# Joining the recurrence's groups of matrix products to 15 a chunk in the joint attention and recurrence stage, and planning the stage's order anew

## What was changed

The groups of a chunk are 15 in place of 20. "turn_bk" goes into "gram_k" (the new "key"), "ax" into "yt0", "out" into "s" (the new "so"), and the mean of squares "var" of chunk c into a group of chunk c + 2 ("yt1" for even chunks, "tf" for odd ones); only the last two chunks keep a group of their own for it. The products are the same, in other parts of the same PSUM banks, except that "var" of the odd chunks is now 8 corner products rather than one whole one of 256 columns; its result is evicted on DVE there. POOL's masks of the later levels are an event of their own in every chunk. The durations, hops and the price of a change of tiling in the planner are new, and its TensorE waits up to 0.15 us for a group of the tiling that it is in. The evictions and the wait counts are renumbered to match.

```diff
-PRODUCTS = ["gram_b", "gram_k", "turn_bk", "ax", *[f"{w}{lv}" for lv in range(LEVELS) for w in ("yt", "t") if (w, lv) != ("t", LEVELS - 1)],
-            "tf", "wu", "gr", "s", "out", "var"]
-TO_DVE = {"gram_b", "gram_k", "gr", "s", "tf", *[f"t{lv}" for lv in range(LEVELS - 1)]}
+PRODUCTS = ["gram", "key", *[f"{w}{lv}" for lv in range(LEVELS) for w in ("yt", "t") if (w, lv) != ("t", LEVELS - 1)],
+            "tf", "wu", "gr", "so"]
+TO_DVE = {"gram", "key", "gr", "so", "tf", *[f"t{lv}" for lv in range(LEVELS - 1)]}
...
-ON_PE = {"gram_b": 0.7, "tf": 0.47, "gr": 0.92, "s": 0.7, "out": 0.7, "var": 0.25, **{f"t{lv}": 0.24 for lv in range(LEVELS - 1)}}
...
+ON_PE = {"gram": 0.7, "key": 0.93, "yt0": 0.93, "tf": 0.47, "gr": 0.93, "so": 1.4, "var": 0.35, **{f"t{lv}": 0.235 for lv in range(LEVELS - 1)}}
...
 HOP = 0.2
+NEAR = 0.1
+OVERLAP = {"dve": 0.86, "act": 0.86}
...
-TURN_AROUND = 0.1
+TURN_AROUND = 0.15
+PATIENCE = 0.15
...
+        if eng == "pe" and tiled:
+
+            same = [x for x in ready[eng] if tiled[x] == now]
+            soon = [ready[eng][x] for x in same if ready[eng][x] <= free[eng] + PATIENCE]
+            if soon and not any(ready[eng][x] <= at for x in same):
+                free[eng] = max(free[eng], min(soon))
+                continue
...
-            event(("window", s), "pool", 0.3 + 3.0 * us, ("scale", s))
+            event(("window", s), "pool", 0.65 + 5.1 * us, ("scale", s))
...
-            before = {"gram_b": [out_of("var", c - 2)],
...
-                      "var": [("square", c)]}.get(name, [n and out_of(PRODUCTS[n - 1])])
...
-            if name == "gram_b":
-                event(("masked", c), "pool", 4.6 if c >= 2 else 2.0, out_of(name))
...
+            joins = name == ("tf" if crossed(c) else "yt1") and c >= 2
+            before = {"gram": [c >= 2 and ("y", c - 2)],
+                      "yt0": [("turned", c), ("masked", c)],
+                      "yt1": [out_of("t0"), ("levels", c)],
+                      "so": [out_of("gr"), out_of("so", c - 1)]}.get(name, [n and out_of(PRODUCTS[n - 1])])
+            event(("rw", c, name), "pe", ON_PE.get(name, 0.47) + (0.47 if crossed(c) else 0.24) * joins, *before)
+            event(("out_of", c, name), "dve" if name in TO_DVE else "act", OUT_OF.get(name, 0.58) + (0.47 if joins else 0.0), ("rw", c, name))
+            if name == "gram":
+                event(("masked", c), "pool", 2.4, out_of(name))
+                event(("levels", c), "pool", 3.1, ("masked", c), *([("masked", 1), ("out_of", 1, "key"), c and ("levels", 0)] if c < 2 else []))
+            if name == "key":
+                event(("turned", c), "act", 0.58, out_of(name))
+            if name == "so":
+                event(("y", c), "act", 1.15, out_of(name))
+            if joins:
+                event(("inverse", c - 2), "dve", 1.7, out_of(name))
+        if c >= NCH - 2:
+            event(("rw", c, "var"), "pe", ON_PE["var"], ("y", c))
+            event(("out_of", c, "var"), "act", OUT_OF["var"], ("rw", c, "var"))
+            event(("inverse", c), "dve", 1.7, ("out_of", c, "var"))
...
-        return e[0] == "values" and "columns" or e[0] == "rw" and (e[2] != "var" or not crossed(e[1])) and "corners" or "whole"
-
-    return in_order(engine, takes, needs, tiling=tiling)
+        return {"values": "columns", "rw": "corners"}.get(e[0], "whole")
+
+    takes = {e: us * OVERLAP.get(engine[e], 1.0) for e, us in takes.items()}
+    return in_order(engine, takes, needs, dict.fromkeys(needs, NEAR), tiling)
...
+                def var_of(block):
+
+                    if c < 4:
+                        pe.wait_ge(means_in, 32)
+                    for p, r, to in of_corners(crossed(c)):
+                        mm = nc.tensor.matmul(at(p, to, block), mean_pair[rows(r), rows(r)], ysq[j][rows(r), p], start=True, stop=True)
+                    return mm
...
-                def sum_of(*terms):
+                def sum_of(block, *terms):
...
-                if name == "gram_b":
+                    return mm
...
-                        act("var", c - 2)
-                    group((0, lambda p: B[j][:, p], lambda p: flat(across(c, p)), 2 * CH),
-                          (2, lambda p: across(c, p)[:, 0, :], lambda p: B[j][:, p], CH))
-                elif name == "gram_k":
-                    dve("gram_l")
-                    group((0, lambda p: K[j][:, p], lambda p: flat(across(c, p)), 2 * CH))
-                elif name == "turn_bk":
+                        act("square", c - 2)
+                    done(group((0, lambda p: B[j][:, p], lambda p: flat(across(c, p)), 2 * CH),
+                               (2, lambda p: across(c, p)[:, 0, :], lambda p: B[j][:, p], CH)))
+                elif name == "key":
                     if c < 2:
                         pe.wait_ge(eye_in, 16)
-                    dve("gram_k")
-                    group((0, lambda p: B[j][:, p], unit, CH), (1, lambda p: K[j][:, p], unit, CH))
-                elif name == "ax":
-                    act("turn_bk")
-                    pe.wait_ge(V_in[j], (64 if crossed(c) else 32) * (c // 2 + 1))
-                    group((0, lambda p: AR[j][:, p, 0, :], unit, CH), (1, lambda p: GK[j][:, p, 0, :], lambda p: V[j][:, p], CH))
+                    dve("gram_l")
+                    done(group((0, lambda p: K[j][:, p], lambda p: flat(across(c, p)), 2 * CH),
+                               (2, lambda p: B[j][:, p], unit, CH), (3, lambda p: K[j][:, p], unit, CH)))
                 elif name[:2] == "yt":
 
                     lv = int(name[2:])
                     if lv == 0:
-                        act("ax")
+                        act("turn_bk")
+                        pe.wait_ge(V_in[j], (64 if crossed(c) else 32) * (c // 2 + 1))
                         pool("start")
                         pool("lev0")
                     else:
                         dve(f"t{lv - 1}")
                         pool(f"lev{lv}")
-                    group((0, lambda p: LTm[j][:, lv, p], lambda p: T0[j][:, p], CH), (1, lambda p: T0[j][:, p], unit, CH))
+                    mm = group((0, lambda p: LTm[j][:, lv, p], lambda p: T0[j][:, p], CH), (1, lambda p: T0[j][:, p], unit, CH))
+                    if lv == 0:
+                        mm = group((2, lambda p: AR[j][:, p, 0, :], unit, CH), (3, lambda p: GK[j][:, p, 0, :], lambda p: V[j][:, p], CH))
+                    if lv == 1 and c >= 2 and not crossed(c):
+                        mm = var_of(2)
...
                 elif name == "tf":
                     act(f"yt{LEVELS - 1}")
-                    group((0, lambda p: YT[j][:, p, 0, :], lambda p: YT[j][:, p, 1, :], CH))
+                    mm = group((0, lambda p: YT[j][:, p, 0, :], lambda p: YT[j][:, p, 1, :], CH))
+                    done(var_of(2) if c >= 2 and crossed(c) else mm)
...
                 elif name == "wu":
-                    dve("tf")
-                    group((0, lambda p: YT[j][:, p, 1, :], lambda p: flat(AX[j][:, p]), 2 * CH))
+                    dve("var_before" if c >= 2 and crossed(c) else "tf")
...
-                elif name == "s":
+                    done(group((0, lambda p: WU[j][:, p, 0, :], lambda p: flat(GB[j][:, p, 1:3, :]), 2 * CH)))
+                elif name == "so":
...
-                    sum_of((lambda p: GB[j][:, p, 3, :], lambda p: V[j][:, p]),
+                    sum_of(0, (lambda p: GB[j][:, p, 3, :], lambda p: V[j][:, p]),
                            (lambda p: GB[j][:, p, 2, :], lambda p: WU[j][:, p, 1, :]),
                            (lambda p: GR[j][:, p, 1, :], lambda p: M[j][:, p]))
-                elif name == "out":
-                    pe.wait_ge(state, c + 1)
-                    sum_of((lambda p: V[j][:, p], lambda p: GK[j][:, p, 1, :]),
-                           (lambda p: WU[j][:, p, 1, :], lambda p: GB[j][:, p, 1, :]),
-                           (lambda p: M[j][:, p], lambda p: GR[j][:, p, 0, :]))
-                elif crossed(c):
+                    done(sum_of(1, (lambda p: V[j][:, p], lambda p: GK[j][:, p, 1, :]),
+                                (lambda p: WU[j][:, p, 1, :], lambda p: GB[j][:, p, 1, :]),
+                                (lambda p: M[j][:, p], lambda p: GR[j][:, p, 0, :])))
+                else:
                     act("square")
-                    nc.tensor.matmul(features(j), mean_pair[:], ysq[j][:].rearrange("p q c -> p (q c)"),
...
-                    if c == 0:
-                        pe.wait_ge(means_in, 32)
-                    act("square")
-                    for p, r, to in corners:
-                        mm = nc.tensor.matmul(at(p, to, 0), mean_pair[rows(r), rows(r)], ysq[j][rows(r), p], start=True, stop=True)
-                    mm.then_inc(products[j], 1)
...
+                    copy_of(j, both(YT[j][:]), result(j, 0, 2 * CH))
+                    if name == "yt0":
+                        copy_of(j, both(AX[j][:]), result(j, 2, 2 * CH))
```

(166 more changed lines are left out.)

35 lines of the change are left out of this document (10 added, 25 removed).

## The computation

```python
def rwkv7_mixer(r, k, v, ...):
    ...
    def step(state, inp):
        r_t, w_t, k_t, v_t, kk_t, a_t = inp
        sa = jnp.einsum('bhvk,bhk->bhv', state, -kk_t)
        state = (state * w_t[:, :, None, :] + sa[..., None] * (kk_t * a_t)[:, :, None, :]
                 + v_t[..., None] * k_t[:, :, None, :])
        return state, jnp.einsum('bhvk,bhk->bhv', state, r_t)
    ...
    _, y = lax.scan(step, state0, (heads(r), heads(decay), heads(k), heads(v),
                                   kk.transpose(1, 0, 2, 3), heads(a)))
    ...
    var = jnp.mean(jnp.square(y - mu), -1, keepdims=True)
    y = ((y - mu) * lax.rsqrt(var + RWKV_GN_EPS)).reshape(B, T, C)
    ...

def nsa_mixer(...):
    ...
        s_s = jnp.einsum('bgrqd,bgqkd->bgrqk', qb, ks) * scale
        p_s = masked_softmax(s_s, pos_s <= t[:, None])
        o_s = jnp.einsum('bgrqk,bgqkd->bgrqd', p_s.astype(vs.dtype), vs)
        ...
        s_w = jnp.einsum('bgrqd,bgkd->bgrqk', qb, kw) * scale
        p_w = masked_softmax(s_w, (pos_w[None, :] >= 0) & (rel >= 0) & (rel < WINDOW))
        o_w = jnp.einsum('bgrqk,bgkd->bgrqd', p_w.astype(vw.dtype), vw)
        return gb[..., 0:1] * o_c + gb[..., 1:2] * o_s + gb[..., 2:3] * o_w
```

## Where the time went without the edit

| quantity | before |
|---|---|
| time, median of 3 runs | 2499.07 us (2496.43 to 2499.35) |
| the profiled execution's own time | 2501.89 us |
| its span | 2500.1 us |
| PE busy | 2464.7 us (99%) |
| DVE busy | 1671.6 us (67%) |
| ACT busy | 1048.5 us (42%) |
| POOL busy | 191.6 us (8%) |
| mean granted TensorE clock | 0.995 |

### One profiled run, no edit

The page is one execution under the profiler, slowest core; times in us unless marked ns, Lnnn a source line. Parts: engine busy times, 40 slices in busy tenths (PEclk is TensorE's granted clock), DMA queues, the critical chain, the costliest instruction groups (busy, mean ns, idle before and its releaser), DMA issues. The chain is left out here.

```text
span 2500.1 us, 46924 instructions
## 1 busy us (share of the span) xinstructions
PE 2464.7 (99%) x19328; PEld 2018.4 (81%) x19328; DVE 1671.6 (67%) x2492; ACT 1048.5 (42%) x1827; POOL 191.6 (8%) x212
## 2 busy tenths in 40 slices
PE   8999999999999999999999999999999999999999
PEld 7888888888877778977888877877788888888887
DVE  6976676678654474567877778634458776676676
ACT  4422322355443353456666564523343322323443
POOL 0000000000000000034454430000000000000000
PEclk9999999999999999989999999999999999999999
DMA  4223323654442358942212116501122323326464
GB/s 153 96 89 122 115 78 119 236 184 151 139 134 62 101 159 258 241 124 57 53 47 57 33 45 236 178 8 34 68 76 97 127 67 122 125 68 219 139 201 149
DMA packets 281163, 297.79 MB, mean 119 GB/s; under 512 B 75483, under 2 KB 211864, under 8 KB 280984
## 3 DMA queue, kind: packets, MB, share of 16 engines
q1 hardware_dynamic: 279976, 294.33, 37.7%
q10 hardware_dynamic: 1008, 0.92, 0.1%
HBM read 208.57 MB, written 81.36 MB: 116 GB/s over the span
## 5 line engine op out<-in xcount | busy, mean ns | idle before, releaser
L1246 PE MATMUL f_ps<-hi,f_wh 128*128 128x512 f32 x656 | 255.6, 390 | 0.8 <-DVE f_wl L930 0.8
L1248 PE MATMUL f_ps<-hi,f_wl 128*128 128x512 f32 x656 | 255.2, 389 | 0.0
L2900 PE MATMUL f_ps<-hi,f_ahead_h 128*128 128x512 f32 x384 | 160.0, 417 | 0.8 <-PEq L72 0.8
L1246 PE MATMUL f_ps<-f_t3h,f_t2h 128*128 128x512 f32 x392 | 152.5, 389 | 0.0
L1247 PE MATMUL f_ps<-f_t3l,f_t2h 128*128 128x512 f32 x392 | 152.5, 389 | 0.0
L1248 PE MATMUL f_ps<-f_t3h,f_t2l 128*128 128x512 f32 x392 | 152.5, 389 | 0.0
L2902 PE MATMUL f_ps<-hi,f_ahead_l 128*128 128x512 f32 x384 | 150.0, 390 | 0.0
L2901 PE MATMUL f_ps<-one_lo,f_ahead_h 128*128 128x512 f32 x384 | 149.8, 390 | 0.0
L1246 PEld LDWEIGHTS f_ps<-hi,f_wh 128*128 128x128 f32 x656 | 123.2, 188 | 27.1 <-issue 1.7
L1248 PEld LDWEIGHTS f_ps<-hi,f_wl 128*128 128x128 f32 x656 | 123.2, 188 | 25.5
L1247 PE MATMUL f_ps<-one_lo,f_wh 128*128 128x512 f32 x344 | 133.9, 389 | 0.0
(11 more groups left out here) (639 smaller groups left out, 6586.1 us busy)
## 6 DMA issues: line engine op xcount, KB each, us to landing
act<-one_y SPq DMA_DIRECT2D x30, 512.0 KB, 3.6
f_work<-act SPq DMA_DIRECT2D x30, 512.0 KB, 3.6
act<-y SPq DMA_DIRECT2D x30, 512.0 KB, 3.5
arena<-act SPq DMA_DIRECT2D x30, 512.0 KB, 3.7
one_y<-in_w_in SPq DMA_DIRECT2D x25, 512.0 KB, 4.0
early<-in_ffn_w_gate SPq DMA_DIRECT2D x11, 1024.0 KB, 6.2
early<-in_ffn_w_up SPq DMA_DIRECT2D x11, 1024.0 KB, 8.7
f_raw<-in_ffn_w_gate SPq DMA_DIRECT2D x10, 1024.0 KB, 6.3
```

The lines of the kernel that those rows point to most:

```text
L1246: nc.tensor.matmul(out, wh, xh, start=start, stop=False)
L1248: return nc.tensor.matmul(out, wl, xh, start=False, stop=stop)
L2900: nc.tensor.matmul(dense_ps[:, b, cols], w_hi[:, b, k, :], hi[:, k, cols], start=(k == 0), stop=False)
```

## A guess before measuring

TensorE was taken to bound the joint stage. Forty fewer runs (7 us, perhaps towards 10), the odd chunks' mean of squares (2.4) and a little for the planner's waiting gave about 9.5 us saved: 2489.5 us, range 2479 to 2500.

## On the chip

The kernel needs nearly the same time, 0.25% more.

The changed kernel takes 2504.25 us (median of 20 runs, 2498.7 to 2510.64) against 2498.98 us before (20 runs): a ratio of 1.0025, 95% interval 1.0018 to 1.0031. It is slower. The profiled execution took 2506.91 us.

The account below looks back on a forecast made before the run.

Parts of the forecast that it names:

- What bounds the stage: Joint stage: TensorE bounds it, busy 62.42 of 62.50 us in a middle window, while DVE and ACT have room.
- The step that failed: TensorE's few holes, such as 1.6 us idle in one window, may shrink or grow; nothing was put on them.
- The gain from fewer runs: TensorE in the joint stage: forty corner-tiling runs fewer at 0.18 us each give 7 us, perhaps towards 10.
- The sum: Whole kernel: all savings together about 9.5 us, giving 2489.5 us.
- The odd chunks' mean of squares: TensorE: 0.53 us as a whole product becomes 0.23 as 16 corner records, eight times 0.30, saving 2.4 us.
- The strongest way to the other side: Joined groups delay the chain's evictions; eight 1.6 us holes, also lowering the clock, take 13 us: 2503 us; slower 0.09.

## Afterwards

### Why the prediction was wrong

The main cause of the outcome: the joined kernel's static order was planned with latencies that are too short and without the chunk's last operand load, and TensorE, which had hardly a hole in the middle of the stage before, stands and waits on DVE and on DMA. Putting both right in the changed kernel took it from 1.0025 to 0.9973 of the time before. The prediction was 2489.5 us, range 2479 to 2500, faster at 0.68; measured were 2504.25 us and a ratio of 1.0025 (1.0018 to 1.0031).

- **What bounds the stage** was right. TensorE was busy for 249.88 of 250 us in the middle of the stage before, and for 240.07 after. A hole in its sequence is therefore lost time; gaps of over 0.45 us grew by 12.5 us in all.
- **The step that failed** was to put nothing on new holes ("may shrink or grow with the new order"). The diff itself named the price: hops (the planner's allowance between one event and the next) halved to 0.1 us, evictions cut to 0.86 of their length, and a chunk's first group made ready by the eviction of y, the recurrence's output two chunks earlier, with no event for its load. Both can be shown. With only the latencies put back the changed kernel fell from a ratio of 1.0025 to 0.9999 (0.9987 to 1.0012), and its long gaps from 20.9 to 15.0 us; on the old 20 groups the new planner cost 1.0022 with the short latencies and 1.0000 (0.9991 to 1.0009) without them. With the load then added to the plan the ratio fell on to 0.9973 (0.9963 to 0.9983), 6.6 us by the medians; all but 0.2 of TensorE's 5.7 us of waits on the loads went, and the long gaps came to 9.1 us, against 8.4 before. Whether the hops or the factor on the evictions did more is open, as they were put back together.
- **The two causes do not simply add.** With the short latencies left in, planning the loads gave 1.0015 (1.0006 to 1.0024), an interval that overlaps that of the changed kernel: the waits on the loads turned into waits on DVE.
- **The gain from fewer runs** (stretches of TensorE's order in one tiling) was hidden, and its size per run stays open. Corner runs fell by the forty forecast (183 to 143), but that is partly luck: the joined groups with the old planner have 152, and the changed kernel with only the latencies put back 158; the rest came with the short latencies. The joined kernel with both faults put right has 44 runs of one tiling in all fewer than before (488 against 532) and is 0.27% faster, 6.7 us. That is 0.15 us a run, near the 0.18 read from the trace, if all of it came from the runs, and this isn't shown. Its mean granted clock was higher too, 0.9979 against 0.9965 over the runs; an estimate from these two is up to about 3.5 us (0.0014 of 2490) of the 6.7. And in the profiled executions what lies outside the long gaps shrank by 12.0 us in this kernel, 0.27 us a run, but by only 6.4 us for 119 runs in the changed one, 0.05 a run. The Trainium skill's "TensorEngine Tiling (Array Packing)", section "Key Properties", says that changing the tiling mode drains TensorE. The trace before agrees in so far as a run of 64 corner records took 0.18 us more than at the pace within a run; what that time goes into it doesn't show.
- **The sum**, 9.5 us saved, came out close to the 2490.64 us of the joined kernel with both faults put right, but it belonged to an order that the change didn't have; with the price of a run open, that too is luck.
- **Fewer runs did not make up for the new gaps.** The changed kernel has 119 runs fewer than before; everything outside the long gaps became 6.4 us shorter, and the gaps grew by 12.5 us. The planner's wait of up to 0.15 us for its own tiling is not what lost it on the 20 groups: without that wait their order had 524 runs and stayed at 1.0026 (1.0015 to 1.0036). So the loss there does not come from having few runs. On the joined groups the wait was not taken out alone.
- **The odd chunks' mean of squares** was mis-sized: 2.4 us were forecast from 0.23 us for 16 corner records, and the trace shows 0.47 against 0.53 before, 0.06 each, 0.5 us for eight. The odd chunks' products go straight, each half of the rows into its own half of the columns, and only two of the four corners work; the even chunks' cross for half the pairs, and 16 records in such an order take 0.23 us. The order of the corners stood in the diff.
- **The strongest way to the other side** came nearly to the measured time: eight new holes of 1.6 us behind the longer groups, 13 us, and 2503 us. It was given a chance of 0.09, which was far too little. Its mechanism was only in part right. The joined groups with the old planner were slower too (1.0012), but the longest of TensorE's waits there were those on the loads (6.9 us), with 1.7 us of the scores on DVE behind them. And the holes did not lower the clock: it was 1.00 in the 250 us from 1187.5 on, and 0.996 over the span against 0.995 before.

What stays open: the join with the old planner and the loads planned gave 1.0013 (1.0004 to 1.0022), not the gain that the same groups and loads had with the new durations at full latency. Its waits were 3.9 us on POOL and one of 2.9 us on DVE, and POOL's scaling is planned at 2.2 us there against 3.9. The two differ in the durations, in the price of a change of tiling (0.1 against 0.15 us) and in the waiting for the own tiling; which of these makes the difference wasn't isolated.

### What to carry to other kernels

Where an engine runs a static order at 99%, the planner's latencies are part of the kernel: a change that shortens them, or makes a group ready by an event ahead of its load, is read as new waits on the bound engine before its savings are added up. Count every producer of a joined group, the DMA issues too, and ask whether what used to lie between producer and user is still there. When a saving shows fewer instructions or fewer switches and no time, look for the waits that took their place, and put back the latencies before giving up the join.

### What the runs showed of the hardware that was not expected

- The last operand of an odd chunk reached TensorE 4.0 us behind the issue of its first transfer (1257.88 to 1261.91), with three transfers issued one behind the other until 1260.3. A transfer of this tensor took 2.2 to 2.8 us from issue to landing (medians by size in the kernel before). The Trainium skill's "DMA: Bandwidth & Descriptors", in the anatomy of one DMA, gives a fixed cost of about 2 us, for the path through GpSimd. These transfers, issued by SP, lie near that.
- Eight products of 64 by 64 (16 records) take 0.23 us in an order that uses all four corners and 0.47 us in one that uses only the two on the diagonal; which corners work is read from the code, the times from the trace.
